# The recurrent part of a three-layer kernel: masked products that share banks, a lower factor copied by ScalarE, and an inverse applied ahead of the scan

## The chip, the core and the metric

One NeuronCore of a Trainium2 chip runs the whole program in one launch. The metric is the device time of that launch in microseconds. The engines are TensorE (PE; its weight loads are PEld), VectorE (DVE), ScalarE (ACT), GpSimd (POOL) and SyncE (SP), which here only issues transfers.

## The reference, cut to what matters

Layer one, on 512 tokens of width 1024, adds the outputs of an attention group and of a recurrent group and then a mixture of 32 experts; two further layers of another kind follow. Only the recurrent group is touched. It has 8 heads with a 64x64 state each, one step per token:

```
def step(state, inp):
    r_t, k_t, v_t, kk_t, b_t, d_t = inp
    sa = einsum('bhvk,bhk->bhv', state, -kk_t)
    state = (state * d_t[:, :, None, :] + sa[..., None] * b_t[:, :, None, :]
             + v_t[..., None] * k_t[:, :, None, :])
    return state, einsum('bhvk,bhk->bhv', state, r_t)
```

The outputs are normalised by head, a bonus term is added, the sum is gated, and all of it is projected by `w_o` together with the attention's output.

## The kernel before, in words

**Chunks and pairs.** The recurrence runs in its chunked form: 8 steps (`n`) of 64 tokens, for one pair of heads at a time, 128 features on the 128 partitions. The pairs are `c` = 0 to 3. Inside a step everything is products of 64x64 blocks; of the four blocks of a tile, `hh` names the head and `tp` the half of the partitions. An fp32 product leaves two records of TensorE and two of its weight load in the trace, so 16 products show as x32. Half of the working tiles exist twice, by `q = c % 2`, so that one pair's scan runs beside the next pair's preparation.

**Preparing a pair** (`rwkv_prepare`, line 159), in this order. `rows`, `decay`, `mix`, `root` and `factors` make the scaled keys and values: two small matmuls (lines 888, 890), tanh and exponentials on ScalarE, a matmul of squares (line 894), a scan and elementwise work on VectorE. ScalarE loads another function table at the end of `read` and another in `decay`. `first` makes two masked products of all chunks, abT and ab, and `second` makes ak, br and kr (line 920). Each product is 16 small matmuls into two banks, one for each head, and uses half of each bank. `masks` and `others` multiply them by triangular masks on VectorE: abT by `lower` into MT and by `lev1T` into TT, ab by `lev1` into TI, and ak, br and kr into MK, MB and MR. TI and TT get the identity added. Then the inverse of a unit triangular block matrix grows by doubling, for levels 2, 4, 8, 16 and 32: `cross` (MT by TI, masked to XX on VectorE) and `grow` (TT by XX added to TI, XX by TT added to TT), all of line 1037. In between stand `hats`, `bonus` (lines 898, 902), `turned` (transposes, line 1029, copied by ScalarE) and `keyed` (line 932: MK by the turned values, copied by ScalarE to KV). `read` (line 958) multiplies TKA by the finished inverse TI; ScalarE copies the two results to RD, and a table load follows on its queue.

**Scanning a pair** (`rwkv_scan`). Each `step` starts the new state's bank (line 973) and the output's bank (977), makes TI by KV (981) into a third bank and adds RD by the state there (985), and RT by the state to the output (988). VectorE copies the third bank to US (1546). `state` adds TKB by US to the state's bank (996) and US by MB to the output's (1001); VectorE updates the state ST (1555, 1557), and ScalarE copies the output. After the last step come `mean`, `spread` (lines 1018, 1022) and `output`.

**The order** is one list for all engines (`rwkv_order`, line 208): pair c+1's preparation with pair c's steps put between its parts (`STEPS_BEHIND`, line 194), so steps 0 to 2 stand in the front of the preparation and steps 3 to 7 beside the inverse. Pair 0's preparation has no scan beside it but latent matmuls of the output projection (line 643); the last scan has early matmuls of it (line 1012). Each engine works through its own queue in that order.

**Banks.** PSUM has eight banks. Each result is a job; jobs get the banks in turn (`rwkv_jobs`, line 247, and `job_names`), so a job waits (`emptied`) until the job eight places before it was read out (`taken`). A pair's masked products are ten jobs, so kr's two get the banks of abT, which VectorE gives back at line 1522. The inverse's first cross product is the job after kr.

```
for x, (l_, r_) in list(PRODUCTS.items())[0:2] if part == "first" else list(PRODUCTS.items())[2:]:
    ...
    for hh in range(2):
        pe.e.wait_ge(*pe.emptied(f"m{x}{c}_{hh}"))
```

Behind the recurrent part, SyncE loads the experts' weights into tiles that the recurrent part frees; line 2919 waits for the last pair's output.

Of the kernel before, what the change touches and what calls it, by code (L numbers as in the profile page):

```python
# [22 lines left out]
P = 128  # L23
# [42 lines left out]
MASKS = ["upper", "upper_eq", "lower", "lev1", "lev1T", "lev2", "lev4", "lev8", "lev16", "lev32", "eye"]  # L66
EARLY_COLS = [("perm96", 128)] + [(name, 64) for name in MASKS] + [
    ("causal", 512), ("scan_keep", 512), ("inv_freq", 1), ("iota32", 32), ("iota4", 4), ("spare_row", 8), ("row_index", NPAIR), ("row_names", P), ("filling", 124)]
# [75 lines left out]
PRODUCTS = {"abT": ("AT", "BT"), "ab": ("BT", "AT"), "ak": ("KT", "AT"), "br": ("BT", "RT"), "kr": ("KT", "RT")}  # L144

# [101 lines left out]
def rwkv_jobs(part, c, n):  # L247
# [3 lines left out]
    if part == "latent":  # L251
        return [f"wp{c}"] if n[0] == 0 else []
    blocks = [f"m{x}{c}_{hh}" for x in PRODUCTS for hh in range(2)]
# [4 lines left out]
            "read": [f"rta{c}_{pp}" for pp in range(2)],  # L258
            "step": [f"cu{c}_{n}", f"cy{c}_{n}"] + ([f"cs{c}_{n}"] if n < NCH - 1 else []), "state": [],
# [65 lines left out]
def build(nc, ts_, out):  # L325
# [41 lines left out]
    with ExitStack() as ctx:  # L367
# [512 lines left out]
        def rwkv_pe(pe, part, c, n):  # L880
# [29 lines left out]
            elif part in ("first", "second"):  # L910
                pe.e.wait_ge(*pe.nth("factors" if part == "first" else "late_factors", c + 1))
                for x, (l_, r_) in list(PRODUCTS.items())[0:2] if part == "first" else list(PRODUCTS.items())[2:]:
                    left, right = W[l_], W[f"RT{q}"] if r_ == "RT" else W[r_]
                    pss = [bank_of(f"m{x}{c}_{hh}") for hh in range(2)]
                    for hh in range(2):
                        pe.e.wait_ge(*pe.emptied(f"m{x}{c}_{hh}"))
                    for i_ in range(NT):
                        for pp in range(2):
                            for hh in range(2):
                                i = mm(pss[hh][halves_[pp], 64 * i_:64 * i_ + 64], left[halves_[hh], tk(2 * i_ + pp)],  # L920
                                       right[halves_[hh], tk(2 * i_ + pp)], start=True, stop=True)
                                if i_ == NT - 1 and pp == 1:
                                    i.then_inc(pe.fills(f"m{x}{c}_{hh}"), 1)
            elif part == "keyed":
# [3 lines left out]
                for hh in range(2):  # L928
                    pe.e.wait_ge(*pe.taken(f"mak{c}_{hh}"))
# [4 lines left out]
            elif part == "cross":  # L934
                pe.e.wait_ge(*pe.emptied(f"ix{c}_{n}"))
                pe.e.wait_ge(*pe.nth("tinv", c + 1)) if n == 2 else pe.e.wait_ge(*pe.taken(f"iy{c}_{n // 2}"))
# [13 lines left out]
            elif part == "read":  # L950
# [4 lines left out]
                for i_ in range(NT):  # L955
                    for hh in range(2):
                        for pp, tp in enumerate(halves_):
                            i = mm(bank_of(f"rta{c}_{pp}")[halves_[hh], 64 * i_:64 * i_ + 64], W["TKA"][tp, fe(hh, i_)],
                                   W[f"TI{q}"][tp, blk(hh, i_)], start=True, stop=True)
                            if i_ == NT - 1 and hh == 1:  # L960
                                i.then_inc(pe.fills(f"rta{c}_{pp}"), 1)
            elif part == "step":
                i_, pp = n // 2, n % 2
                tp = halves_[pp]
                ps, py = bank_of(f"cu{c}_{n}"), bank_of(f"cy{c}_{n}")
                if n == 0:
                    pe.e.wait_ge(*pe.taken(f"rwk{c}"))
# [11 lines left out]
                pe.e.wait_ge(*pe.emptied(f"cu{c}_{n}"))  # L979
                for hh in range(2):  # L980
# [2211 lines left out]
```

## Time and profile before

| | us |
|---|---|
| median of three runs | 2341.66 |
| the three runs | 2335.95 to 2343.01 |
| the profiled execution, its own time | 2333.55 |
| its span, first to last instruction | 2331.7 |
| TensorE busy in the span | 2253.7 (97%) |
| VectorE, ScalarE busy | 1253.5 (54%), 758.8 (33%) |

The profile is of one execution, and durations in what follows come from it. A busy TensorE is not TensorE at its peak: matmuls overlap, and their ends are modelled. In rows in order of time the first value is the start in us from the beginning of the span, the second the length of the group, and the brackets say how long the engine was idle before it and which engine and line ended that wait. Line 508 is the helper through which all of VectorE's two-input operations are recorded, 514 that of its three-input ones, 518 and 522 those of ScalarE, and 528 its table load.

### The profile page before, as it was taken

To read this page: it belongs to the slowest core of one execution; us is meant where nothing else is said; L and a number is where in the kernel's file an instruction comes from. 1 tells how busy PE (TensorE), PEld (TensorE's weight loads), DVE (VectorE), ACT (ScalarE), POOL (GpSimd) and SP (SyncE) were. 2 spreads that over 40 slices of the span, in tenths; PEclk is the share of its full clock that TensorE was granted. 3 is DMA by queue.
4 is the path that set the end of the run, shared out by engine and by line. 5 is a ranking of instruction groups with operands and counts; after the bars stand their busy time and mean duration, and the time that the engine had idled before them with its cause. 6 is when DMAs were issued, how large, how long until landed. Compare 5 with 4: busy or idle time off the path is not lost.

```text
span 2331.7 us, 31152 instructions
## 1 busy us (share of the span) xinstructions
PE 2253.7 (97%) x12630; PEld 1658.6 (71%) x12630; DVE 1253.5 (54%) x2155; ACT 758.8 (33%) x1200; POOL 713.9 (31%) x331
## 2 busy tenths in 40 slices
PE   8989798989999999999999999999999999999999
PEld 3565566644444876688888888888767887888887
DVE  6775666456655228743566674111675446676700
ACT  3555123231112445422333332233433224333311
POOL 4320000110000331244444444444223444444443
PEclk9999999999999999999999999999999999999999
DMA  4262000289998321133333332233212333333322
GB/s 179 72 144 88 15 3 2 89 359 405 421 420 345 131 82 55 55 100 94 96 93 97 100 98 80 87 109 101 73 46 82 93 98 92 98 100 95 95 94 87
DMA packets 78862, 289.69 MB, mean 124 GB/s; under 512 B 7232, under 2 KB 8640, under 8 KB 78208
## 3 DMA queue, kind: packets, MB, share of 16 engines
q1 hardware_dynamic: 75808, 281.43, 35.8%
q0 software_dynamic: 1152, 4.19, 0.4%
q8 instruction: 102, 1.67, 0.3%
q10 hardware_dynamic: 1760, 2.06, 0.3%
q14 instruction: 40, 0.33, 0.0%
HBM read 277.90 MB, written 18.15 MB: 127 GB/s over the span
## 4 chain that ended last, share of the span: by engine, by line
PE 84%; DVE 9%; issue 3%; ACT 2%; DMA 1%; SPq 1%; POOL 0%; DVEq 0%; ACTq 0%; another core or an unknown queue 0%
PE bank L2226 13%; PE bank L2228 13%; PE bank L2227 13%; PE bank L1777 4%; PE bank L2378 3%; PE bank L2376 3%; PE bank L2377 3%; DVE arena L508 3%; PE bank L1037 2%; PE bank L2211 2%; PE bank L2213 2%; PE bank L2212 2%; DVE arena L514 2%; PE bank L1805 2%; PE bank L667 1%
## 5 line engine op out<-in xcount | busy, mean ns | idle before, releaser
L1950 POOL TENSOR_TENSOR ring_low<-ring,W_high 128x1024 fp32r<-128x1024 f32 x252 | 606.3, 2406 | 1096.5 <-ACT W_high L518 1096.5
L2226 PE MATMUL bank<-H_high,W_high 128*128 128x512 f32 x1408 | 555.2, 394 | 7.9 <-ACT arena L518 5.9
L518 ACT ACTIVATE W_high<-ring 128x1024 fp32r<-128x1024 f32 x264 | 279.8, 1060 | 855.4 <-PE bank L2228 551.5
L2228 PE MATMUL bank<-H_high,ring_low 128*128 128x512 f32 x1408 | 548.6, 390 | 0.0
L2227 PE MATMUL bank<-H_low,W_high 128*128 128x512 f32 x1408 | 548.4, 389 | 0.0
L2226 PEld LDWEIGHTS bank<-H_high,W_high 128*128 128x128 f32 x1408 | 264.3, 188 | 77.6 <-issue 23.2
L2227 PEld LDWEIGHTS bank<-H_low,W_high 128*128 128x128 f32 x1408 | 264.4, 188 | 55.6 <-issue 1.9
L2228 PEld LDWEIGHTS bank<-H_high,ring_low 128*128 128x128 f32 x1408 | 264.3, 188 | 55.4
L508 DVE TENSOR_TENSOR arena<-bank,root 128x512 f32<-128x512 f32 x116 | 79.6, 688 | 292.0 <-PE bank L2228 291.8
L518 ACT ACTIVATE arena<-bank 128x512 f32<-128x512 f32 (+5 forms) x189 | 81.4, 449 | 276.9 <-PE bank L1001 73.1
L514 DVE SCALAR_TENSOR_TENSOR arena<-arena 128x512 f32<-128x512 f32 (+2 forms) x64 | 118.0, 1844 | 99.2 <-ACT arena L522 98.6
L508 DVE TENSOR_TENSOR arena<-arena 128x512 f32<-128x512 f32 (+5 forms) x181 | 159.7, 885 | 7.6 <-DMA arena<-in_p 3.5
L514 DVE SCALAR_TENSOR_TENSOR X<-bank,X 128x512 f32<-128x512 f32 x32 | 22.1, 691 | 215.0 <-PE bank L2378 201.2
L2376 PE MATMUL bank<-arena_split,W_high 128*128 128x512 f32 x352 | 137.1, 390 | 0.1
L2377 PE MATMUL bank<-arena_split,W_high 128*128 128x512 f32 x352 | 137.0, 389 | 0.0
L2378 PE MATMUL bank<-arena_split,ring_low 128*128 128x512 f32 x352 | 137.0, 389 | 0.0
L514 DVE SCALAR_TENSOR_TENSOR arena<-arena,bank 64x64 f32<-64x64 f32 (+2 forms) x112 | 52.7, 473 | 136.7 <-ACT arena L522 78.8
L514 DVE SCALAR_TENSOR_TENSOR arena<-arena,p 128x512 f32<-128x512 f32 x104 | 103.3, 994 | 40.8 <-ACT arena L522 39.0
L522 ACT ACTIVATE arena<-arena 128x512 f32<-128x512 f32 (+3 forms) x182 | 109.2, 619 | 49.1 <-DVE arena L508 14.8
L2211 PE MATMUL bank<-arena_split,W_high 128*128 128x512 f32 x256 | 99.9, 390 | 2.8 <-DVE arena_split L508 2.8
L2213 PE MATMUL bank<-arena_split,ring_low 128*128 128x512 f32 x256 | 99.7, 389 | 0.0
L2212 PE MATMUL bank<-arena_split,W_high 128*128 128x512 f32 x256 | 99.7, 389 | 0.0
(297 smaller groups left out, 3285.8 us busy)
## 6 DMA issues: line engine op xcount, KB each, us to landing
ring<-in_stream SPq DMA_DIRECT2D x287, 512.0 KB, 3.7
arena<-in_stream SPq DMA_DIRECT2D x22, 2048.0 KB, 20.9
arena<-in_stream SPq DMA_DIRECT2D x18, 1024.0 KB, 17.5
ring<-in_stream SPq DMA_DIRECT2D x5, 2048.0 KB, 20.0
H<-in_stream SPq DMA_DIRECT2D x5, 2048.0 KB, 23.1
sorted_x<-in_zero_row SPq DMA_DIRECT2D x4, 2048.0 KB, 14.1
arena<-sorted_x SPq DMA_DIRECT2D x15, 512.0 KB, 19.4
cst<-in_stream SPq DMA_DIRECT2D x7, 1024.0 KB, 18.5
```

The costliest lines, as they stand in the source:

```text
L508: return V.tensor_tensor(o, a, b, op)
L514: return V.scalar_tensor_tensor(out=o, in0=a, scalar=s, in1=b, op0=op0, op1=op1)
L518: return S.activation(o, i, f)
L1950: return G.tensor_tensor(ring_low[:, slot, :], ring[:, slot, :], W_high[:, s % 2, :].bitcast(F32), ALU.subtract)
L2211: mm(bank_of(job)[:, :], wh[:, k, :], high, start=k == ks[0], stop=False)
L2212: mm(bank_of(job)[:, :], wh[:, k, :], low, start=False, stop=False)
L2226: mm(ps[:, :], wh[:, k, :], H_high[:, k, :], start=k == 0, stop=False)
L2227: mm(ps[:, :], wh[:, k, :], H_low[:, k, :], start=False, stop=False)
L2228: i = mm(ps[:, :], wl[:, k, :], H_high[:, k, :], start=False, stop=k == KD - 1)
L2376: mm(ps[:, :], wh[:, t_ % TPS, :], high, start=k == 0, stop=False)
L2377: mm(ps[:, :], wh[:, t_ % TPS, :], low, start=False, stop=False)
L2378: i = mm(ps[:, :], wl[:, t_ % TPS, :], high, start=False, stop=k == KF - 1)
```

## The change

- **Banks.** abT, ab and kr keep two banks each; ak and br share two, ak in the first half and br in the second. ak posts no completion of its own, and VectorE's last mask of br gives the bank back. A pair's masked products are eight jobs, so kr no longer takes abT's banks and the first cross product does.
- **MT.** ScalarE copies abT to MT unmasked, in two pieces; the mask `lower` is gone, and the level masks on XX do its work. VectorE's `masks` begin with ab, and its masks of abT wait for ScalarE's pieces (`lower_in`).
- **The inverse.** At the end of `read`, TensorE multiplies TI by KV for all chunks into one bank (`riv`), and ScalarE copies that back to KV, behind the two copies to RD and ahead of the table load. A step no longer has line 981's products; for `n` > 0 VectorE adds KV to the bank of line 985 instead of copying it, and for `n` = 0 KV is used directly, with no bank and no VectorE operation.
- **Names only.** Two semaphores of the later layers (`Ly`, `Lhid`) become one, `Lhalves`, with the counts shifted by eight; the constants keep their size.

```diff
+SHARED = {"abT": ("f", 0), "ab": ("g", 0), "ak": ("s", 0), "br": ("s", 256), "kr": ("t", 0)}
...
-    blocks = [f"m{x}{c}_{hh}" for x in PRODUCTS for hh in range(2)]
+    blocks = [f"b{x}{c}_{hh}" for x in "fgst" for hh in range(2)]
...
-            "read": [f"rta{c}_{pp}" for pp in range(2)],
-            "step": [f"cu{c}_{n}", f"cy{c}_{n}"] + ([f"cs{c}_{n}"] if n < NCH - 1 else []), "state": [],
+            "read": [f"rta{c}_{pp}" for pp in range(2)] + [f"riv{c}"],
+            "step": ([f"cu{c}_{n}"] if n else []) + [f"cy{c}_{n}"] + ([f"cs{c}_{n}"] if n < NCH - 1 else []), "state": [],
...
-                        pe.e.wait_ge(*pe.emptied(f"m{x}{c}_{hh}"))
+                        if at_ == 0:
+                            pe.e.wait_ge(*pe.emptied(f"b{b}{c}_{hh}"))
...
             elif part == "cross":
                 pe.e.wait_ge(*pe.emptied(f"ix{c}_{n}"))
+                if n == 2:
+                    pe.e.wait_ge(*pe.nth("lower_in", 2 * c + 2))
...
+                pe.e.wait_ge(*pe.emptied(f"riv{c}"))
+                pe.e.wait_ge(*pe.taken(f"rwk{c}"))
+                for hh in range(2):
+                    for i_ in range(NT):
+                        for tp in halves_:
+                            i = mm(bank_of(f"riv{c}")[tp, fe(hh, i_)], W[f"TI{q}"][tp, blk(hh, i_)], W[f"KV{q}"][tp, fe(hh, i_)], start=True, stop=True)
+                i.then_inc(pe.fills(f"riv{c}"), 1)
...
-                pe.e.wait_ge(*pe.emptied(f"cu{c}_{n}"))
-                for hh in range(2):
-                    i = mm(ps[tp, halves_[hh]], W[f"TI{q}"][tp, blk(hh, i_)], W[f"KV{q}"][tp, fe(hh, i_)],
-                           start=n == 0 or hh == 0, stop=True, skip_group_check=True)
                 if n:
+                    pe.e.wait_ge(*pe.emptied(f"cu{c}_{n}"))
                     pe.e.wait_ge(*pe.taken(f"cs{c}_{n - 1}"))
-                    i = mm(ps[tp, 0:P], W[f"RD{q}"][:, tk(n)], W["ST"], start=False, stop=True, skip_group_check=True)
-                i.then_inc(pe.fills(f"cu{c}_{n}"), 1)
-                if n:
+                    mm(bank_of(f"cu{c}_{n}")[tp, 0:P], W[f"RD{q}"][:, tk(n)], W["ST"], start=True, stop=True).then_inc(pe.fills(f"cu{c}_{n}"), 1)
...
-                pe.e.wait_ge(*pe.taken(f"cu{c}_{n}"))
+                pe.e.wait_ge(*pe.taken(f"cu{c}_{n}" if n else f"riv{c}"))
+                us = W["US"] if n else W[f"KV{q}"]
...
+            elif part == "masks":
+                for hh in range(2):
+                    sc.e.wait_ge(*sc.filled(f"bf{c}_{hh}"))
+                    act_(W["MT"][:, 256 * hh:256 * hh + 256], bank_of(f"bf{c}_{hh}")[:, 0:256], ACT.Copy).then_inc(sc.tells("lower_in"), 1)
...
+                sc.e.wait_ge(*sc.filled(f"riv{c}"))
+                act_(W[f"KV{q}"], bank_of(f"riv{c}")[:, :], ACT.Copy).then_inc(sc.takes(f"riv{c}"), 1)
                 if c < 3:
                     exp_tanh_tables()
...
                     for hh in range(2):
-                        dv.e.wait_ge(*dv.filled(f"mabT{c}_{hh}"))
-                        masked("abT", "MT", "lower", hh).then_inc(dv.chained(), 1)
+                        dv.e.wait_ge(*dv.filled(f"bg{c}_{hh}"))
+                        masked("ab", f"TI{q}", "lev1", hh).then_inc(dv.takes(f"bg{c}_{hh}"), 1)
...
                     for hh in range(2):
-                        masked("abT", "TT", "lev1T", hh).then_inc(dv.takes(f"mabT{c}_{hh}"), 1)
+                        dv.e.wait_ge(*dv.nth("lower_in", 2 * c + hh + 1))
+                        masked("abT", "TT", "lev1T", hh).then_inc(dv.takes(f"bf{c}_{hh}"), 1)
...
+                        if x == "br":
+                            dv.e.wait_ge(dv.chain, dv.n)
+                        masked(x, o, mask, hh).then_inc(dv.chained() if x == "ak" else dv.takes(f"b{b}{c}_{hh}"), 1)
...
-            elif part == "step":
-                tp = halves_[n % 2]
+            elif part == "step" and n:
+                tp, i_ = halves_[n % 2], n // 2
+                dv.e.wait_ge(*dv.taken(f"riv{c}"))
                 dv.e.wait_ge(*dv.filled(f"cu{c}_{n}"))
-                V.tensor_copy(w["US"][tp, :], bank_of(f"cu{c}_{n}")[tp, 0:P]).then_inc(dv.takes(f"cu{c}_{n}"), 1)
+                tt(w["US"][tp, :], w[f"KV{q}"][tp, i_ * P:i_ * P + P], bank_of(f"cu{c}_{n}")[tp, 0:P], ALU.add).then_inc(dv.takes(f"cu{c}_{n}"), 1)
```

## Rows read from the trace of the kernel before

**Rows 1.** Order of time, SyncE's queue, 400 to 520 us.

```profile
423.04 0.93 SPq L2874 DMA_DIRECT2D arena<-in_stream  x2
461.78 0.34 SPq L2920 DMA_DIRECT2D arena<-in_before  x1
```

**Rows 2.** The chain that ended last, 200 to 470 us: shares by line.

```profile
by line: PE bank L1037 19.9%; PE bank L643 9.6%; DVE arena L508 7.6%; DVE arena L514 5.0%; ACT arena L522 4.9%; PE bank L1012 4.9%; issue 4.5%; PE bank L985 3.4%; PE bank L760 3.1%; PE bank L988 3.0%; PE bank L1029 2.8%; PE bank L981 2.1%; 
```

**Rows 3.** The same chain piece by piece (start us, us, what), 268 to 326 us.

```profile
269.35 0.71 PE bank L958 x31
...
270.76 1.28 ACT L528
...
273.99 1.10 PE bank L894 x2
...
293.42 0.23 PE bank L981 x4
...
323.83 0.55 ACT arena L518 x2
```

**Rows 4.** Order of time, masked products and masks of pair 1, 262 to 325 us.

```profile
285.08 1.99 PE L920 MATMUL bank<-arena 64*64 64x64 f32 x64 [0.34 <-DVE arena L508]
285.54 1.42 DVE L508 TENSOR_TENSOR arena<-bank,early 128x256 f32<-128x256 f32 x4
287.09 0.69 DVE L508 TENSOR_TENSOR arena<-arena,early 128x512 f32<-128x512 f32 x1
287.70 0.75 DVE L508 TENSOR_TENSOR arena<-bank,early 128x256 f32<-128x256 f32 x2
...
288.60 0.69 PE L920 MATMUL bank<-arena 64*64 64x64 f32 x32 [1.53 <-DVE arena L508]
...
289.08 1.14 PE L1037 MATMUL bank<-arena 64*64 64x64 f32 x32
```

**Rows 5.** Order of time, masked products of pair 0, 215 to 262 us.

```profile
236.61 2.10 PE L920 MATMUL bank<-arena 64*64 64x64 f32 x128
...
240.41 0.69 PE L920 MATMUL bank<-arena 64*64 64x64 f32 x32 [1.70 <-DVE arena L508]
```

**Rows 6.** Order of time, a step of the last scan, 418 to 462 us.

```profile
437.63 0.20 PEld L977 LDWEIGHTS bank<-arena 64*64 64x64 f32 x4
...
438.13 0.19 PEld L985 LDWEIGHTS bank<-arena 128*64 128x64 f32 x2
...
438.60 0.29 DVE L1546 COPY arena<-bank 64x128 f32<-64x128 f32 x1 [1.13 <-PE bank L985]
...
439.35 0.20 PEld L996 LDWEIGHTS bank<-arena 64*64 64x64 f32 x4 [0.33 <-issue]
...
439.46 0.20 PEld L1001 LDWEIGHTS bank<-arena 64*64 64x64 f32 x4
...
439.73 0.30 PEld L1012 LDWEIGHTS bank<-H,ring 128*128 128x128 f32 x2
```

**Rows 7.** Order of time: prices of like products and copies, ScalarE's idle time.

```profile
252.09 1.15 PE L932 MATMUL bank<-arena 64*64 64x64 f32 x32
...
253.29 0.60 ACT L518 ACTIVATE arena<-bank 128x512 f32<-128x512 f32 x1 [3.79 <-PE bank L932]
...
296.19 0.71 ACT L518 ACTIVATE arena<-bank 128x512 f32<-128x512 f32 x2 [12.97 <-PE bank L902]
...
322.38 0.69 PE L958 MATMUL bank<-arena 64*64 64x64 f32 x32
```

**Rows 8.** Order of time, step 6 of pair 1 beside pair 2's inverse.

```profile
360.87 0.69 DVE L508 TENSOR_TENSOR arena<-bank,early 128x512 f32<-128x512 f32 x1
...
361.88 0.51 PE L1037 MATMUL bank<-arena 64*64 64x64 f32 x10
```

**Rows 9.** Busy us by engine in 4 us stretches; the third last value is TensorE's clock.

```profile
284.00:288.00 4.00, 2.73 (x92) 2.35 (x86) 3.79 (x10) 0.00 (x0) 0.00 (x0) 0.62 0.02 4
...
336.00:340.00 4.00, 3.67 (x91) 3.23 (x94) 3.92 (x9) 0.23 (x1) 0.00 (x0) 0.50 0.02 4
```

More of the change, by code:

```diff
@@ L913, in rwkv_pe @@
                     left, right = W[l_], W[f"RT{q}"] if r_ == "RT" else W[r_]
-                    pss = [bank_of(f"m{x}{c}_{hh}") for hh in range(2)]
+                    b, at_ = SHARED[x]
+                    pss = [bank_of(f"b{b}{c}_{hh}") for hh in range(2)]
                     for hh in range(2):
-                        pe.e.wait_ge(*pe.emptied(f"m{x}{c}_{hh}"))
+                        if at_ == 0:
+                            pe.e.wait_ge(*pe.emptied(f"b{b}{c}_{hh}"))
                     for i_ in range(NT):
@@ L1506, in masked @@
                 def masked(x, o, mask, hh):
[L1508 removed]
+                    b, at_ = SHARED[x]
+                    return tt(c64(w[o][:, 256 * hh:256 * hh + 256]), c64(bank_of(f"b{b}{c}_{hh}")[:, at_:at_ + 256]), over(mask, NT), ALU.mult)
                 if part == "masks":
                     for hh in range(2):
[L1512 to L1513 removed]
+                        dv.e.wait_ge(*dv.filled(f"bg{c}_{hh}"))
+                        masked("ab", f"TI{q}", "lev1", hh).then_inc(dv.takes(f"bg{c}_{hh}"), 1)
                     for hh in range(2):
[L1515 to L1519 removed]
+                        dv.e.wait_ge(*dv.taken(f"bg{c}_{hh}"))
                     tt(c64(w[f"TI{q}"]), c64(w[f"TI{q}"]), over("eye", NCH), ALU.add).then_inc(dv.tells("tinv"), 1)
                     for hh in range(2):
[L1522 removed]
+                        dv.e.wait_ge(*dv.nth("lower_in", 2 * c + hh + 1))
+                        masked("abT", "TT", "lev1T", hh).then_inc(dv.takes(f"bf{c}_{hh}"), 1)
                     for hh in range(2):
[L1524 removed]
+                        dv.e.wait_ge(*dv.taken(f"bf{c}_{hh}"))
                     tt(c64(w["TT"]), c64(w["TT"]), over("eye", NCH), ALU.add).then_inc(dv.chained(), 1)
@@ L1527, in rwkv_dve @@
                     for hh in range(2):
-                        dv.e.wait_ge(*dv.filled(f"m{x}{c}_{hh}"))
-                        masked(x, o, mask, hh).then_inc(dv.takes(f"m{x}{c}_{hh}"), 1)
+                        b = SHARED[x][0]
+                        dv.e.wait_ge(*dv.filled(f"b{b}{c}_{hh}"))
+                        if x == "br":
+                            dv.e.wait_ge(dv.chain, dv.n)
+                        masked(x, o, mask, hh).then_inc(dv.chained() if x == "ak" else dv.takes(f"b{b}{c}_{hh}"), 1)
             elif part == "cross":
@@ L2355, in pe_L @@
                     pe.e.wait_ge(*pe.emptied(f"wout{m}"))
-                    i = product(f"wout{m}", wh, wl, range(KD), Y_PARTS, ready="Ly" if m == 0 else None)
+                    i = product(f"wout{m}", wh, wl, range(KD), Y_PARTS, ready="Lhalves" if m == 0 else None)
                     i.then_inc(pe.fills(f"wout{m}"), 1)
@@ L2794, in dve_L @@
                     st(V.tensor_copy(high, t[0]))
-                    tt(low, t[0], high.bitcast(F32), ALU.subtract).then_inc(dv.tells("Ly"), 1)
+                    tt(low, t[0], high.bitcast(F32), ALU.subtract).then_inc(dv.tells("Lhalves"), 1)
                 for m in range(8):
@@ L2831, in dve_L @@
                     st(V.tensor_copy(high, t))
-                    tt(low, t, high.bitcast(F32), ALU.subtract).then_inc(dv.tells("Lhid"), 1)
+                    tt(low, t, high.bitcast(F32), ALU.subtract).then_inc(dv.tells("Lhalves"), 1)
                 for m in range(8):
@@ L3034, in shape_constants @@
     c = {"ident": a == b, "ones": np.ones((P, P)), "blk64": same64,
-         "upper": same64 & (a < b), "upper_eq": same64 & (a <= b), "lower": same64 & (b < a)}
+         "upper": same64 & (a < b), "upper_eq": same64 & (a <= b)}
     for lev in (1, 2, 4, 8, 16, 32):
```

37 lines of the change are left out of this document (15 added, 22 removed).

## The prediction

> **What bounds the kernel now.** The stages behind the recurrent part see its length only as a shift: SyncE issues two loads at 423.04 us and nothing more until 461.78, after the last pair's output [rows 1]. So I hand whatever the part gains or loses to the end in full, and read only that part. I began with its chain of waits by line: block products, latent matmuls, VectorE's and ScalarE's elementwise work, and the scan's L985, L988 and L981 all stand in it [rows 2]. No engine binds it alone, so each pair has to be read by stretch. Pair 1 is the pattern [rows 3]:
>
> - **Front** (from 269 us): read products (L958), two ScalarE copies, a table load that starts when they end (270.76), activations, then a TensorE matmul at 273.99 that waits for them. TensorE's latent matmuls follow, then step 1, whose copy opens a long run of VectorE's own.
> - **Masks** (285.5 to 290 us): VectorE runs without a gap. TensorE sits idle for 1.53 us, because the fifth masked product needs the bank that VectorE still reads (line 916 waits for the masks of line 1522); the first cross product goes behind it, at 289.08 [rows 4]. Pair 0 has the same wait, 1.70 us [rows 5]; pairs 2 and 3 repeat pair 1.
> - **Steps 3 to 7 beside the inverse** (291 to 318 us): TensorE, nearly back to back. The two inverse products of a step advance the chain by 0.23 us (293.42) [rows 3].
> - **The last scan** (427 to 452 us), beside early matmuls: TensorE again, with VectorE's answers ready in time [rows 6].
>
> **The change, part by part.**
>
> *Masked products.* With eight banks instead of ten, ak and br lie in one, and kr takes a bank of its own, free since the step before. VectorE drops two of its first four masks. Its path to the release of the first bank is now: two masks 0.71 (half of 1.42), a hand-off 0.13 (285.54 + 1.42 to 287.09), the identity add 0.61 (to 287.70), half of the pair of masks 0.38, and 0.15 until TensorE starts (288.45 to 288.60): 1.98 us after 285.54, so 287.52 [rows 4]. TensorE's side: the 64 records end at 287.07, and 32 more take 0.48 until the next line starts (288.60 to 289.08): 287.55. The later of the two replaces 289.08, **1.5 us less**. The cross product now waits for the bank that VectorE frees at 287.4, where it used to wait for one freed earlier, and this is contained. Four pairs: **-6.0**. From below: if the cross product still started after both halves and their identity add, 0.4 + 0.8 later, 0.3 a pair would remain; from above 1.7, pair 0's whole idle time [rows 5]. I take 1.5, as all its parts are rows of this place.
>
> *ScalarE's copies of the lower factor.* Two pieces of 128x256 cost about 0.3 each (323.83: two in 0.55) [rows 3]. ScalarE idles for 12.97 us before 296.19 [rows 7], and the product they read is the first that TensorE makes, so they end before VectorE wants them. Cost 0; without that cover, 0.6 a pair. VectorE's extra wait between the ak and br masks is a 0.13 hand-off. In pairs 1 to 3 it is covered, since TensorE is the later one there; in pair 0 nothing else covers it: **+0.1**. The merged semaphore of the later layers and the unused mask column cost nothing: they add no instruction and no bytes.
>
> *The inverse moved out of the step.* The step loses two products (four records). Their slot between weight loads is 0.50 from the product before to the one after (437.63 to 438.13), while the like change of shape with nothing in between costs 0.27 (439.46 to 439.73) [rows 6]: 0.23 goes, as the chain says. The Trainium skill (TensorEngine Tiling (Array Packing), section Key Properties) says that changing the tiling mode drains TensorE; the step changes from 64x64 to 128x64 with or without the two products. If no such fixed price remained, the slot itself, 0.38 (0.50 less 0.12 for the load before), would go: 0.15 more in the 16 places where I count 0.23 below, and a sum 2.4 larger. I take 0.23, as both rows are of this scan.
>
> In the last scan steps 1 to 7 lose 0.23 each: **-1.6**. VectorE's answer, at 438.60 + 0.29, stands 0.46 before the state update that reads it (439.35), so TensorE remains the later. Beside the inverse, steps 3 and 4 lose 0.23; from step 5 on VectorE's mask limits it. It ends at 361.56 and TensorE goes on at 361.88 [rows 8]; less a hand-off of 0.15 that is 0.17. With 0.17, 0.17 and 0.1 (step 7's state update is later still): 0.9 a pair, three pairs: **-2.7**. VectorE's copy becomes an add with a second operand: from 0.28 (the copy) to 0.36 (a mask of twice its columns, 1.42/4); I take 0.29, the copy being its size. At most 0.07 on steps 1 and 2 in VectorE's own run, 0.4 in all.
>
> *The new product and its copy.* Sixteen small products behind the read: 1.15 us as keyed's of the same form [rows 7], from 0.69 (the read's own 32 records) to 2.1 (at half clock). ScalarE's 128x512 copy is 0.60 [rows 7], and it stands **ahead of the table load** on ScalarE's queue; the next pair's first products are behind it on TensorE's. Pair 0 to 1: read products end at 270.06, the new ones at 271.2, the copy at 271.8, against 270.76: +1.0, and the matmul at 273.99 moves by as much. Step 1 in that front gives 0.23 back: **+0.8**. Pairs 1 to 2 and 2 to 3: ScalarE is busy with the preceding norm until 324.38, and TensorE's new products, behind a read that started at 322.38 [rows 7], are done by then; only the copy is added: 0.60 - 0.23, twice: **+0.8**. Pair 3 has no table load, and its step 0 ends in a wait for the third output anyway: **+0.1** for a bank that frees one product later.
>
> Sum: -6.0 + 0.1 - 1.6 - 2.7 + 0.8 + 0.8 + 0.1 = **-8.5 us**. The profiled execution took 2333.55 us (span 2331.7, and 1.85 around it): 2325.0. It was 8.1 under the median of the three runs, so against 2341.66 I forecast **2333.2**.
>
> **The rivals.**
>
> *A, the wait only changes its name.* The cross product would still start near 289, because its new bank is freed after the masks of the transposed factor, as in the lower bound above. For: TensorE and VectorE are within 0.1 of each other in that sum. Against: the release is put behind the first of the two. Then -6.0 becomes -1.2 and the total -3.7: 2338.0.
>
> *B, the steps do not shrink.* If VectorE's masks and state updates end the steps anyway, -4.3 goes: -4.2, 2337.5. The 0.17 us in rows 8 speak for it beside the inverse; the 0.46 in rows 6 against it in the last scan.
>
> *C, TensorE's clock (the side that is slower).* The granted clock averaged 0.62 over 284 to 288 us and 0.50 over 336 to 340 [rows 9], behind stretches in which TensorE waited for VectorE; there it falls from 2.4 to 1.2 GHz. At the low level 64 products' records took 1.99 [rows 4], against 128 in 2.10 in pair 0 [rows 5]: each us at the low level costs about half a us where TensorE binds. The change makes the front longer by 0.4 to 0.8 and takes products from it, so the fall may last longer and reach the stretch from 291 on. Today's low time there is 4 us in 336 to 340; as much again in three pairs costs 6 and leaves -2.5: 2339.2. It ends slower by more than 7.0 once 31 us more are at the low level (8.5 + 7.0, doubled), ten in each of pairs 1 to 3, in a bound stretch of 31 us: 2349. Against it: TensorE gets denser from 287 on. The Trainium skill (TensorE: Matmul & The Clock Gate, Part 1) says that the throttled state is the default and that activity releases it; by that the thinner front is the risk, and the trace agrees in where the clock falls.
>
> **How the numbers follow.** About 0.3%, 7.0 us, is what a measurement can tell from no change. The forecast has 0.66, of which 0.06 measures under 7.0, as 8.5 is only 1.5 above it. A 0.12, B 0.07 and C's smaller form 0.10 fall within; C's larger form 0.05 is slower. So faster 0.60, same 0.35, slower 0.05. The range: the largest gain is the forecast with the front hidden (1.6), the full slot (2.4) and the upper bound of the masks (0.8): -13.3, 2328.4. The three runs lie 2335.95 to 2343.01, so I allow 2 more on either side: 2326. The other end takes in A and B, and C's smaller form: 2341.
>
> **What would show it.** Right: line 920's idle time of 1.5 to 1.7 us four times is gone and the first cross product starts about 2 us behind VectorE's first mask; a step of the last scan is 0.23 shorter; one ScalarE copy of 0.6 ahead of each table load, and the matmul of line 894's place 0.6 to 1.0 later after the read. Wrong: an idle time of TensorE on VectorE ahead of the first cross product of 1 us or more, unchanged steps, more slices with a clock under 1, or a stretch from the last pair's output to the end that is longer or shorter by more than 2 us.

## The result and the profile after

The changed kernel takes **2322.82 us** (median of 12 runs, 2321.17 to 2326.48), the kernel before 2333.52 (12 runs, 2328.65 to 2343.01): 10.7 us between the medians, and a ratio of **0.9948, 95% interval 0.9936 to 0.9960**, which is about 12 us. Of the twelve runs of the kernel before, the three known before the prediction are the slowest; the mean of the other nine is 2332.5, 9.3 above that of the changed kernel. Two later sets of runs gave 0.9956 [0.9941, 0.9971] and 0.9950 [0.9932, 0.9968]. The profiled execution has a span of 2322.0 us (time 2323.87), against 2331.7. So it is faster, as forecast, but by more, and it lies below the range.

The profile says where. SyncE's queue, in order of time, answers to [rows 1]:

```profile
416.06 0.92 SPq L2890 DMA_DIRECT2D arena<-in_stream  x2
453.31 0.34 SPq L2936 DMA_DIRECT2D arena<-in_before  x1
```

The load that waits for the last pair's output is issued 8.47 us earlier (461.78 to 453.31). Of this 0.36 was there before the change acts, since the first masked product starts at 236.25 and not at 236.61. "The part" below always runs from that product to the last pair's mean: 215.82 us before, **207.70** after, 8.1 us less. The two spans differ by 9.7: the stage behind gives 1.2 more. Whether that is chance stays open: from the last mean to the end it takes 1879.3 and 1879.5 us in the two profiles of the kernel before and 1877.7 to 1878.0 in the three of the changed kernel, but 1876.4 to 1882.0 over all fourteen, and the 1876.4 is of the kernel before with work added (e_before_warm).

Next the masked products, in order of time, pair 1 and then pair 0 (start us, us, engine, line, tiles; in brackets the idle time before and who ended it). They answer to [rows 4, 5]; line 923 is the old 920, 1045 the old 1037:

```profile
282.74 4.64 PE L923 MATMUL bank<-arena 64*64 64x64 f32 x160
...
283.91 0.66 ACT L519 ACTIVATE arena<-bank 128x256 f32<-128x256 f32 x2 [0.86 <-PE bank L923]
...
285.14 0.76 DVE L509 TENSOR_TENSOR arena<-bank,early 128x256 f32<-128x256 f32 x2
286.00 0.69 DVE L509 TENSOR_TENSOR arena<-arena,early 128x512 f32<-128x512 f32 x1
...
287.21 1.10 PE L1045 MATMUL bank<-arena 64*64 64x64 f32 x32
```

```profile
236.25 2.56 PE L923 MATMUL bank<-arena 64*64 64x64 f32 x160
239.40 1.15 PE L1045 MATMUL bank<-arena 64*64 64x64 f32 x32 [0.59 <-DVE arena L509]
```

All 160 records now go out in one piece, where 128 were followed by a wait of 1.53 or 1.70 us and 32 more. In pair 1 ScalarE's two copies are done (284.57) before VectorE starts its masks, two in place of four. There TensorE is later than VectorE, and at its low level, 1.2 GHz, for most of the time: the same 160 records take 2.56 us in pair 0 and 4.64 in pair 1.

The front of pair 1, first ScalarE's queue, then TensorE's, answers to [rows 3]:

```profile
268.82 0.66 ACT L519 ACTIVATE arena<-bank 128x256 f32<-128x256 f32 x2 [16.21 <-PE bank L963]
269.95 0.60 ACT L519 ACTIVATE arena<-bank 128x512 f32<-128x512 f32 x1 [0.48 <-PE bank L972]
270.57 1.28 ACT L529 ACT_TABLE_LOAD   x1
```

```profile
268.08 0.69 PE L963 MATMUL bank<-arena 64*64 64x64 f32 x32 [0.94 <-DVE arena L509]
268.57 1.35 PE L972 MATMUL bank<-arena 64*64 64x64 f32 x32
...
273.79 1.10 PE L895 MATMUL bank<-arena,matrices 128*128 128x512 f32 x2 [0.52 <-ACT arena L523]
```

From the read's start to the table load it is 2.49 us, where it was 1.41 (269.35 to 270.76): the new product (line 972), a wait of 0.48 for it and its copy of 0.60 cost 1.08 here.

A step of the last scan, in order of time, answers to [rows 6]:

```profile
430.31 0.20 PEld L989 LDWEIGHTS bank<-arena 64*64 64x64 f32 x4
...
430.57 0.19 PEld L994 LDWEIGHTS bank<-arena 128*64 128x64 f32 x2
...
431.12 0.29 DVE L509 TENSOR_TENSOR arena<-arena,bank 64x128 f32<-64x128 f32 x1 [0.97 <-PE bank L994]
...
431.79 0.20 PEld L1004 LDWEIGHTS bank<-arena 64*64 64x64 f32 x4 [0.33 <-DVE arena L509]
```

The slot from the weights ahead of the inverse to those behind it is 0.26, where it was 0.50, and VectorE's add takes 0.29, as its copy did. The last scan (last read to last mean) takes 25.22 in place of 26.72.

And the clock in stretches of 4 us (columns as in [rows 9]; a clock of 1.00 is 2.4 GHz, of 0.50 1.2 GHz), which the prediction made its third rival:

```profile
280.00:284.00 4.00, 3.19 (x60) 2.59 (x64) 3.89 (x9) 0.31 (x2) 0.00 (x0) 0.53 0.00 0
284.00:288.00 4.00, 4.00 (x152) 3.85 (x146) 3.75 (x9) 0.57 (x2) 0.00 (x0) 0.61 0.02 4
288.00:292.00 4.00, 3.12 (x88) 2.77 (x82) 3.69 (x10) 0.00 (x0) 0.00 (x0) 1.00 0.02 4
```

TensorE falls to the low level earlier in pair 1 than before, and is back from 288 on, in both kernels. Worked out from such stretches (each is twice what its clock lacks to 1, times its length), the part holds 17.2 us at the low level, where the profile of the kernel before has 13.6. So in these two executions the clock did not help the changed kernel.

### The profile page after: what moved, and what is told of

Its sections match the earlier page's. It is cut to its first block, busy times and chain, and to the rows that moved or that the text cites. A ratio compares the mean times of both kernels' runs of the same rounds, so it can differ in the third digit from the quotient of the medians.

```text
span 2322.0 us, 31213 instructions
## 1 busy us (share of the span) xinstructions
PE 2250.3 (97%) x12630; PEld 1654.4 (71%) x12630; DVE 1250.3 (54%) x2143; ACT 763.3 (33%) x1212; POOL 713.9 (31%) x331
## 4 chain that ended last, share of the span: by engine, by line
PE 85%; DVE 8%; issue 3%; ACT 2%; DMA 1%; POOL 0%; SPq 0%; DVEq 0%; ACTq 0%; another core or an unknown queue 0%; POOLq 0%
PE bank L2242 13%; PE bank L2244 13%; PE bank L2243 13%; PE bank L1793 4%; PE bank L2392 3%; PE bank L2394 3%; PE bank L2393 3%; DVE arena L509 3%; PE bank L1821 2%; PE bank L1045 2%; PE bank L2227 2%; PE bank L2229 2%; PE bank L2228 2%; DVE arena L515 2%; PE bank L668 1%
## 5 line engine op out<-in xcount | busy, mean ns | idle before, releaser
L519 ACT ACTIVATE arena<-bank 128x512 f32<-128x512 f32 (+6 forms) x201 | 86.3, 449 | 261.2 <-PE bank L1009 69.6
## 6 DMA issues: line engine op xcount, KB each, us to landing
H<-in_stream SPq DMA_DIRECT2D x5, 2048.0 KB, 21.2
```

The lines of the kernel that those rows point to most:

```text
L519: return S.activation(o, i, f)
```

## The experiments

The table holds what was timed: median, ratio to the kernel before with its 95% interval, and the mean granted clock that the executions show. The kernel before ran beside each group. "Part" is that of the one profiled execution of each kernel, worked out from the starts in its trace. "At 0.990 or less" counts the runs with so low a mean clock. The last column is the start of the first cross product less that of the first masked product, in pairs 0 to 3.

```
kernel           runs  median   ratio [95%]              clock        at 0.990   part    first cross
                                                         of the runs  or less    us      product, pairs 0..3
before (group 1)  35   2336.09  -                        0.985-0.994  15         215.82  4.28 5.94 5.94 5.95
 (first profile)
e_after_again     12   2325.57  0.9956 [0.9941, 0.9971]  0.992-0.993   0         207.37  3.16 4.35 4.47 4.56
e_banks           12   2332.14  0.9983 [0.9966, 0.9999]  0.991-0.993   0         212.64  3.37 5.03 5.03 5.04
e_banks_mt        12   2329.14  0.9972 [0.9958, 0.9986]  0.992-0.994   0         211.35  3.15 4.55 4.56 4.34
e_inverse         12   2334.87  0.9987 [0.9968, 1.0005]  0.988-0.993   9         218.03  4.29 5.94 5.95 6.34

before (group 2)  17   2336.41  -                        0.986-0.993   7         -
e_before_warm     12   2338.39  1.0011 [0.9997, 1.0024]  0.988-0.993   4         222.81  4.30 6.33 6.34 5.95
e_warm             6   2324.88  0.9951 [0.9934, 0.9968]  0.993-0.996   0         208.05  3.15 4.56 4.35 4.56
e_late_copy        6   2323.77  0.9950 [0.9933, 0.9967]  0.992-0.993   0         205.33  3.15 4.56 4.34 4.35
e_both             5   2322.26  0.9942 [0.9924, 0.9960]  0.989-0.993   1         207.26  3.15 4.34 4.35 4.35

before (group 3)  17   2335.51  -                        0.988-0.993   5         -
e_before_look      1   2345.37  -                        0.988         1         223.92  4.29 6.34 5.94 5.95
e_before_fill     12   2334.57  0.9992 [0.9982, 1.0003]  0.991-0.994   0         217.32  4.28 6.23 5.97 5.94
e_late_copy_2      6   2320.69  0.9936 [0.9918, 0.9954]  0.992-0.994   0         205.36  3.15 4.56 4.34 4.35
e_after_3          6   2325.87  0.9950 [0.9932, 0.9968]  0.991-0.994   0         207.84  3.16 4.56 4.34 4.56
```

**The two halves of the change, each alone.** First the banks without ScalarE's copies:

```diff
+SHARED = {"abT": ("f", 0), "ab": ("g", 0), "ak": ("s", 0), "br": ("s", 256), "kr": ("t", 0)}
...
-                    pss = [bank_of(f"m{x}{c}_{hh}") for hh in range(2)]
+                    b, at_ = SHARED[x]
+                    pss = [bank_of(f"b{b}{c}_{hh}") for hh in range(2)]
...
                         masked("abT", "MT", "lower", hh).then_inc(dv.chained(), 1)
```

> The kernel before with the shared banks alone: ak and br in one bank, kr in a bank that is free since the step before; VectorE still masks the lower factor itself, and the scan is as before. If the masks' gain comes from the two masks that ScalarE takes off VectorE as much as from the bank, the first cross product starts 0.7 us later than in the changed kernel after VectorE's first mask (2.7 us in place of about 2.0 in pair 0), so about 0.8 us a pair is left: -3 us against the kernel before. If the bank alone was the wait, -5 to -6 us. If the wait only changes its name, 0 to -1. In the stretch from the last pair's output to the end: if it got 1.2 us shorter in the changed kernel by the change, it has no reason to do so here; if it only differs from run to run, it differs here too.

The part is 3.2 us shorter. The cross product comes 0.91 us earlier in each of the four pairs, so 3.6 us by the bank alone. In order of time in pair 0:

```profile
238.05 2.56 PE L923 MATMUL bank<-arena 64*64 64x64 f32 x160
...
238.79 1.41 DVE L509 TENSOR_TENSOR arena<-bank,early 128x256 f32<-128x256 f32 x4
...
241.42 1.15 PE L1040 MATMUL bank<-arena 64*64 64x64 f32 x32 [0.81 <-DVE arena L509]
```

From VectorE's first mask it is 2.63 us, as expected. What is left is still a wait for a bank: the cross product's own, which was abT's. VectorE frees it with the first of its two masks behind the identity add, which start at 240.95, so its four masks and the add stand ahead of it.

Then with ScalarE's copies, still without the new product:

```diff
+            elif part == "masks":
+                for hh in range(2):
+                    sc.e.wait_ge(*sc.filled(f"bf{c}_{hh}"))
+                    act_(W["MT"][:, 256 * hh:256 * hh + 256], bank_of(f"bf{c}_{hh}")[:, 0:256], ACT.Copy).then_inc(sc.tells("lower_in"), 1)
```

> The kernel before with the shared banks and ScalarE's copies of the lower factor, and the scan as before (the inverse is still in the step, no new product or copy). My account of the changed kernel has the masks at -5.3 us in its traces, so -5 us here, the cross product 2.0 us after the first mask in pair 0 as in the changed kernel, and steps as long as in the kernel before (-1.5 us of the last scan is not there). If the two halves of the change depend on one another (the masks' gain eaten by the steps, or the clock falling because of the later front), the part gets shorter by 3 or less, or by more than 6.

```profile
239.32 0.66 ACT L519 ACTIVATE arena<-bank 128x256 f32<-128x256 f32 x2 [6.43 <-PE bank L923]
239.79 0.76 DVE L509 TENSOR_TENSOR arena<-bank,early 128x256 f32<-128x256 f32 x2 [0.42 <-PE bank L923]
...
241.73 1.15 PE L1042 MATMUL bank<-arena 64*64 64x64 f32 x32 [0.59 <-DVE arena L509]
```

Pair 0 gains only 0.22 more by them (3.37 to 3.15): VectorE now waits 0.42 for the second product, where it could begin on the first when it still made the lower factor. In pairs 1 to 3, where VectorE comes late to the masks anyway, it is 0.5 to 0.7. The part is 4.5 us shorter (5 expected), and the last scan is as long as before (26.72).

The inverse alone:

```diff
+                            i = mm(bank_of(f"riv{c}")[tp, fe(hh, i_)], W[f"TI{q}"][tp, blk(hh, i_)], W[f"KV{q}"][tp, fe(hh, i_)], start=True, stop=True)
+                i.then_inc(pe.fills(f"riv{c}"), 1)
...
-                    i = mm(ps[tp, halves_[hh]], W[f"TI{q}"][tp, blk(hh, i_)], W[f"KV{q}"][tp, fe(hh, i_)],
-                           start=n == 0 or hh == 0, stop=True, skip_group_check=True)
...
-                V.tensor_copy(w["US"][tp, :], bank_of(f"cu{c}_{n}")[tp, 0:P]).then_inc(dv.takes(f"cu{c}_{n}"), 1)
+                tt(w["US"][tp, :], w[f"KV{q}"][tp, i_ * P:i_ * P + P], bank_of(f"cu{c}_{n}")[tp, 0:P], ALU.add).then_inc(dv.takes(f"cu{c}_{n}"), 1)
```

> The kernel before with the second half of the change alone: inverse times keyed values as one product and one ScalarE copy ahead of the scan, steps without it; masked products in ten banks and VectorE's masks as before. From the traces: steps -3.0 beside the inverse, -1.5 in the last scan, -0.6 in the fronts, +2.05 for the new product and copy ahead of the table load: -3.1 us. If the slot's full price went (0.38 a step), -5. If the steps do not shrink, +1.5 to +2. VectorE's wait ahead of the first cross product stays at 1.5 us a pair.

This one missed. Its part is 2.2 us longer, not 3.1 shorter, and the timed ratio leaves no gain that can be told from none. By stretches the steps did shrink: read to read 52.66 and 49.93 (53.03 and 50.62 before), last scan 25.22 (26.72). But from the third read to the fourth it took 57.48 in place of 52.71, with TensorE's clock at 0.50 in four slices of 4 us running, 392 to 408 us. Such a stretch at the low level is called a spell below. And of its twelve runs the two with a mean clock of 0.993 took 2325.75 and 2327.18, the ten others, at 0.988 to 0.991, 2332.16 to 2339.18. So the clock matters in the timed runs too.

**The changed kernel again.**

> The changed kernel once more, for the spread of its stretches. My sum, 8.5 us less for the recurrent part, gives a ratio of 0.9964 to the kernel before; the twelve runs gave 0.9948. If what goes beyond the sum lies in the expert stage and differs from run to run, the part from its start to the last pair's output is again 8.1 us shorter than in the kernel before, within 0.3, and the stretch from there to the end differs from the first profile of this kernel by 0.5 us or more. If the change makes that stretch shorter, it is again 1.2 us shorter than in the kernel before.

The part is 207.37, 8.45 shorter than in the first profile of the kernel before, just outside the 8.1 within 0.3. The stretch behind it differs from the first profile of this kernel by 0.2 only, not by the 0.5 that I named for chance; it is again shorter than in the kernel before, by 1.4. That answers to the other case, a stretch made shorter by the change, but two profiles do not settle it.

The 35 runs beside it are the finding: the kernel before spreads from 2327.09 to 2346.41 us, and time goes with clock. At 0.994 its runs take 2327.09 to 2331.39, at 0.985 2344.65 to 2346.41; a least squares line gives 1.80 us for each 0.001 and 2332.3 us at 0.993. By the same slope the others stand at, for 0.993: e_banks 2330.1, e_banks_mt 2328.2, e_inverse 2328.4, the changed kernel 2324.7. By that line the halves give 4.1 and 4.0 at an equal clock, and the whole 7.6. The changed kernel has none of the low runs. Beside it in this group, the two other kernels with shared banks have none in 24, and e_inverse, which keeps the ten banks, has nine in 12.

**Where the low clock comes from.** Two kernels fill a wait of TensorE in the kernel before with work that nobody needs. One fills the wait for VectorE in step 2, ahead of the masked products (in the trace of the kernel before, pair 1):

```profile
280.86 0.43 PE L985 MATMUL bank<-arena 128*64 128x128 f32 x2 [1.35 <-DVE arena L514]
```

```diff
-                    for hh in range(2):
+                    for hh in [0, 1] * (12 if n == 2 and c < 3 else 1):
                         mm(bank_of(f"cs{c}_{n}")[halves_[hh], 0:64], W[f"TKK{q}"][tp, fe(hh, i_)], W[f"TKV{q}"][tp, fe(hh, i_)],
```

> The kernel before with one thing added: the first two state products of step 2 of pairs 0 to 2 are computed twelve times over (the same values), so that TensorE works, on nothing needed, in the 1.35 to 1.67 us in which it waits for VectorE ahead of the next pair's masked products. The 35 runs of the kernel before have mean granted clocks from 0.985 to 0.994 and times from 2327 to 2346 us, about 1.8 us more for each 0.001 less. Theory: the longer ones hold more time at the low clock around the masked products, because TensorE waits there. Then this kernel's runs stand at 0.992 to 0.994 alone, its slices show 1.0 at the fall's place, and its median is 3 to 5 us below the kernel before, with no change at the masks (TensorE's wait of 1.5 us for the bank stays). Rival: the clock falls for work that lies elsewhere (or for all waits of the front together); then the clocks keep their spread and the time grows by up to 0.5 us a pair, 0 to +1.5.

That theory fell: the clocks keep their spread (0.988 to 0.993), the time does not drop, and the profiled execution has two long spells. In pair 1 TensorE now works through the wait (279.31), but waits for the bank as before, and is at the low level into the inverse:

```profile
279.31 1.39 PE L973 MATMUL bank<-arena 64*64 64x64 f32 x42
...
288.85 1.14 PE L920 MATMUL bank<-arena 64*64 64x64 f32 x32 [1.52 <-DVE arena L508]
...
292.57 3.36 PE L1037 MATMUL bank<-arena 64*64 64x64 f32 x58 [0.87 <-DVE arena L508]
```

The other fills the wait for the bank of the fifth product, between the masked products and the first cross product:

```diff
-                    for i_ in range(NT):
+                    for again, i_ in [(r, i_) for r in range(3 if x == "br" else 1) for i_ in range(NT)]:
```

> The kernel before, with br's masked products computed three times over (the same values), so that TensorE works through most of the 1.5 us in which it waits for the bank of kr; nothing comes earlier by it. The kernels with shared banks had no run under a mean granted clock of 0.991 in 48 runs; those with ten banks (before, the inverse alone, step 2 filled) had about half of theirs at 0.985 to 0.990. Theory: it is this wait of TensorE that lets a spell at the low clock go on in some executions. Then this kernel's runs stand at 0.991 to 0.994 as well, and its median is 2 to 3 us below the kernel before although it does more. Rival: the low spells go with the ten-bank order in another way, or with the length of the part; then the clocks keep their spread, and the time is the same or up to 2 us longer (64 records more take 2.0 us at the low clock, of a wait of 1.53).

> The kernel before once more, to see where its longer executions spend their time. Theory: with a mean granted clock of 0.990 or less, the slices of one of the pairs 1 to 3 stay at 0.50 for 10 us and more from the masked products on, into the inverse, and the step from one read to the next is 4 to 8 us longer there than 50.6 to 53.0 us. Rival: the low clock lies in the stages ahead of the part or behind it, and the part is as long as in the first profile.

The second profile of the kernel before came at 2345.37 us and 0.988. Its slices in pair 1:

```profile
284.00:288.00 4.00, 3.25 (x64) 2.64 (x68) 3.90 (x8) 0.22 (x1) 0.00 (x0) 0.56 0.00 0
288.00:292.00 4.00, 2.52 (x87) 2.19 (x80) 3.73 (x10) 0.00 (x0) 0.00 (x0) 0.50 0.02 4
292.00:296.00 4.00, 3.07 (x68) 2.94 (x70) 1.76 (x4) 0.00 (x0) 0.00 (x0) 0.50 0.00 0
296.00:300.00 4.00, 4.00 (x76) 4.00 (x74) 2.81 (x7) 0.00 (x0) 0.00 (x0) 0.50 0.02 4
300.00:304.00 4.00, 4.00 (x11) 2.00 (x10) 2.46 (x6) 0.00 (x0) 0.00 (x0) 0.50 0.00 0
304.00:308.00 4.00, 4.00 (x39) 2.72 (x38) 0.64 (x3) 2.66 (x6) 0.00 (x0) 0.88 0.00 0
```

and TensorE in order of time there:

```profile
286.59 3.93 PE L920 MATMUL bank<-arena 64*64 64x64 f32 x128
292.05 1.13 PE L920 MATMUL bank<-arena 64*64 64x64 f32 x32 [1.53 <-DVE arena L508]
...
295.77 3.36 PE L1037 MATMUL bank<-arena 64*64 64x64 f32 x58 [0.88 <-DVE arena L508]
```

The low level (1.2 GHz) goes on through the wait of 1.53 into the inverse, where 58 block products' records take 3.36 us; the changed kernel's trace has the same in 1.91 (289.20). From the first read to the second it takes 58.47 us, against 53.03 in the first profile, from the second to the third 53.26 against 50.62. The part is 8.1 us longer, of 11.8 between the two executions, and holds 34.1 us at the low level in place of 13.6; 3.45 more lie ahead of it (its first masked product is at 240.06, not 236.61). With the bank's wait filled:

```profile
284.00:288.00 4.00, 4.00 (x138) 3.74 (x140) 3.92 (x10) 0.22 (x1) 0.00 (x0) 0.50 0.01 4
288.00:292.00 4.00, 3.59 (x136) 3.29 (x129) 2.50 (x6) 0.00 (x0) 0.00 (x0) 0.74 0.01 4
292.00:296.00 4.00, 3.53 (x81) 3.27 (x82) 3.86 (x11) 0.00 (x0) 0.00 (x0) 1.00 0.02 4
```

```profile
284.26 6.39 PE L920 MATMUL bank<-arena 64*64 64x64 f32 x224
290.49 1.10 PE L1037 MATMUL bank<-arena 64*64 64x64 f32 x32
```

TensorE works without a break from 284.26 into the cross product, and within 288 to 292 (0.74) it comes back to 2.4 GHz. No run of twelve is at 0.990 or less, where the kernel before has 5 of 17 beside it and 27 of 69 over the three groups. The median is 0.9 us lower, not the 2 to 3 expected: the filling costs 1.5 us in the part (217.32 against 215.82; 1.05 of it from the first masked product to the read of pair 0). So this wait let a low spell go on, as far as twelve runs show it: filling it, with the ten banks kept, takes the low runs away, and filling the other wait does not. The shared banks remove it: of 72 runs of kernels without it (the changed kernel, e_banks, e_banks_mt, e_warm and e_late_copy, with repeats) none is at 0.990 or less. Of e_both, below, one of five is; 21.2 us of that execution's low time lie behind the part, where e_late_copy has 10.2. Why a spell goes on in one execution and not in the next is not settled.

**Filling in the changed kernel.** The edit of the first filling, there:

> The changed kernel with the same filling of TensorE's wait in step 2 of pairs 0 to 2. In its two traces the slices around the masked products of pairs 1 to 3 hold 17 us at the low clock, where 160 records of masked products take 4.6 to 4.8 us. If the filling keeps the clock up, the first cross product of pairs 1 and 3 comes 0.3 to 0.6 us earlier after the masks' start and the part gets 1 us shorter; if not, 0 to +1 us by the products added. In neither case the 8 us that the change gained.

Clocks rise to 0.993 to 0.996, but the part is 208.05 and no cross product comes earlier. This filling wins nothing.

**The price of the new product.** ScalarE's copy moved behind the next pair's tanh and square:

```diff
+        def inverse_out(sc, c):
+            sc.e.wait_ge(*sc.filled(f"riv{c}"))
+            act_(W[f"KV{c % 2}"], bank_of(f"riv{c}")[:, :], ACT.Copy).then_inc(sc.takes(f"riv{c}"), 1)
...
+                if c:
+                    inverse_out(sc, c - 1)
```

> The changed kernel with ScalarE's copy of the new product put behind the next pair's tanh and square on ScalarE's queue, so behind its table load, in pairs 0 to 2; pair 3 as it was. If the copy ahead of the table load is the price of the new product (1.08, 0.48 and 0.49 us in the traces), the table loads start 0.6 to 1.1 us earlier after the read, and the part is 1.5 to 2 us shorter. If TensorE's sixteen products are the price, or step 0 now waits for the later copy, 0 or longer.

> The changed kernel with the late copy again, beside the changed kernel on one chip: 1.5 to 2.5 us less than the changed kernel, as the part was in its first profile (205.3 us from the first masked product to the last mean, against 207.4 and 207.7). If that was chance, no difference.

ScalarE's queue, and the matmul that it releases, in the first of the two:

```profile
269.17 0.66 ACT L519 ACTIVATE arena<-bank 128x256 f32<-128x256 f32 x2 [16.19 <-PE bank L963]
269.84 1.28 ACT L529 ACT_TABLE_LOAD   x1
...
272.82 0.59 ACT L519 ACTIVATE arena<-bank 128x512 f32<-128x512 f32 x1
273.44 1.28 ACT L529 ACT_TABLE_LOAD   x1
```

```profile
268.43 0.69 PE L963 MATMUL bank<-arena 64*64 64x64 f32 x32 [0.94 <-DVE arena L509]
...
273.25 1.02 PE L895 MATMUL bank<-arena,matrices 128*128 128x512 f32 x2
```

The table load is back at 1.41 us behind the read, and line 895 at 4.82 (5.71 in the changed kernel). The part is 205.33 and 205.36, 2.0 to 2.5 us shorter than in the three profiles of the changed kernel. Timed beside it, the median is 2320.69 against 2325.87 (six runs each, 2319.01 to 2324.82 and 2322.55 to 2327.48). The other 2.7 us or more lie outside the part: in the two profiles of that group it starts at 233.33 and 238.25, ahead of anything that was edited, so at least that difference is chance. In its group this version is below both kernels.

To this the last kernel adds the move of kr's masked product on TensorE's queue:

```diff
             elif part == "cross":
...
+                if n == 2:
+                    rwkv_pe(pe, "third", c, 0)
```

> The late copy, and also kr's masked products issued behind the first cross product on TensorE's queue instead of ahead of it. In pairs 1 and 3 TensorE at the low clock is the later one ahead of the cross product (32 records of kr take 0.5 to 1.0 us there), in pairs 0 and 2 VectorE is. So 0.4 us in each of pairs 1 and 3 beyond the late copy: 0.8 us less than e_late_copy; if kr's masks are then late for the bonus or the scan's steps, nothing or +0.5.

Moving kr's product brought nothing that can be told from chance. From the second read to the third, where no gain was expected, it is 47.87 us against 47.86. In pair 1 the first cross product comes 0.22 earlier, in pair 3 no earlier, and in the profiled execution a spell in pair 1 went on longer (read to read 51.77 against 50.50), behind a wait of 0.42 us that the move opened ahead of the cross product:

```profile
284.25 3.93 PE L923 MATMUL bank<-arena 64*64 64x64 f32 x128
288.59 1.86 PE L1047 MATMUL bank<-arena 64*64 64x64 f32 x29 [0.42 <-DVE arena L509]
```

The median of its five runs is 1.5 us under that of the late copy's six, whose own runs spread over 5.7. The profiled run is the one at 0.989; of the 6.5 us that its span has beyond the late copy's, 1.9 are in the part, 2.1 ahead of it and 2.5 behind it.

The changed kernel beside the late copy:

> The changed kernel beside the late copy. 10 to 13 us below the kernel before, no run under a mean granted clock of 0.991, the part again 207 to 208 us.

It is at 2325.87 with a part of 207.84, and 9.6 us under the kernel before, a little less than expected.

## Why the prediction missed, step by step

**The step that failed** is the last one of the sum: "It was 8.1 under the median of the three runs, so against 2341.66 I forecast 2333.2." It took the 8.1 us between the profiled execution and the median of three runs as lying outside the change, to be carried over whole. But the median of twelve runs is 2333.52, 8.1 below that of the three. So of the 10.3 us by which the result lies under the forecast, 8.1 are this base and 2.2 are gain beyond the sum (10.7 between the medians, 8.5 forecast). That the first three runs came out slow is, as far as the record shows, the luck of a small sample, and so is part of the size of the miss. That the difference was carried over is the error: in the kernel before such a difference goes with the clock, most of it lies inside the part (8.1 of 11.8 us in the second profile), and 72 runs of kernels with shared banks and without the wait for kr's bank show no such execution. The clocks of the three runs themselves are not on record, so for them this is argued and not shown. The range failed with the base, since its lower end (2326) was counted from 2341.66. Against the profiled execution the same sum gives 2325.0, 2.2 us from the result.

**The sum** of -8.5 us held for executions of about equal clock: -8.1, -8.5 and -8.0 in the part of three profiles, -7.6 in the timed runs at 0.993. It had no term for low runs that the change removes. Over the means of 35 and 12 runs (2336.8 and 2325.5, clocks 0.9905 and 0.9926) the difference is 11.3, of which 3.7 is the clock (2.0 thousandths at 1.80 us). Term by term, by the first profile:

- *Masked products, -6.0:* -5.3, from the first use of the cross product (1.11, 1.50, 1.58 and 1.08 us in pairs 0 to 3). Pairs 0 and 3 fell short, pair 0 since VectorE now starts on the second product and not on the first, pair 3 since at the low clock the masked products took 4.79 us and the cross product's own records 1.45. The extra wait in pair 0 cost 0.2, not 0.1.
- *Copies of the lower factor, 0:* right for the copies themselves; they end ahead of VectorE's masks of abT, which wait for them. That VectorE has to begin on the second product is the price in pair 0, counted above.
- *Last scan, -1.6:* -1.5, 0.21 a step. The Trainium skill (TensorEngine Tiling (Array Packing), section Key Properties) says that a switch of tiling mode drains TensorE; the trace agrees with a price that stayed, as the slot lost 0.24 and not its whole 0.38.
- *Steps beside the inverse, -2.7:* -3.0 (1.04, 0.98, 0.99). VectorE's add takes 0.29, so nothing came back there.
- *New product and copy, +0.8 and +0.8:* the table loads are 1.08, 0.48 and 0.49 later, step 1 gives 0.62 back over the three fronts: +1.4.

**Rival A** (the wait only changes its name) fell: with the banks alone 0.91 us a pair is gone, though a wait for a bank remains. **Rival B** (steps do not shrink) fell in every profile. **Rival C** (the clock) had the right place and, over many runs, the wrong sign. It asked what a thinner front does, and that did happen: the fall in pair 1 comes some microseconds earlier, and the part of the profiled execution holds 17.2 us at the low level in place of 13.6. It did not ask what the wait in [rows 4] already cost the kernel before, in executions other than the profiled one. The Trainium skill (TensorE: Matmul & The Clock Gate, Part 1) says that the number of slow matmuls at a kernel's start varies between runs of one kernel. Here the same kernel ran at mean clocks of 0.985 to 0.994, and of 11.8 us between two of its executions 8.1 lay in the part, which begins some 240 us in. The Trainium skill says in the same part that "activity releases the throttle"; what the filled wait did agrees with that (0 of 12 low runs).

## What to carry to other kernels

Where one program's runs spread by more than the change is worth, set the sum against an execution of known clock, and ask which waits of TensorE the change removes: a short one in a thin stretch can cost more through the clock behind it than by its own length (here a wait of 1.53 us, and 58.47 in place of 53.03 us from read to read). A wait can be tested for this at little cost by filling it with work that nobody needs. And a copy that only a later stage needs can stand behind a table load, not ahead of it.

## What the hardware showed that was not expected

With a wait of 1.53 us filled, no run at a mean clock of 0.990 or less occurred (0 of 12, against 5 of 17 beside it and 27 of 69 in all), while filling the wait of 1.35 us that begins some 7.6 us earlier did not keep them away (4 of 12, against 7 of 17 beside it). And the price of a spell is large: least squares lines over the three groups of the kernel before give 1.5 to 1.9 us of time for each 0.001 of the mean clock of a 2330 us kernel.
